# Weight conversion of a hybrid decoder block, queued and emitted between earlier ScalarE and VectorE instructions

## Chip, cores and metric

The kernel runs on all 8 cores of one Trainium2 chip; each core works on its own batch rows and none of them exchange data. The metric is the device time in microseconds of the slowest core, as a median of runs.

## What is computed

One layer of a decoder trunk with two parallel mixer groups, for 8 prompts of 2048 tokens (one per core) and 128 sample sequences of 8 tokens (16 per core, 128 tokens):

```python
xn = rmsnorm(x); proj = xn @ w_in             # 1024 -> 2048: B | C | xc | u
conv = B * causal_depthwise_conv3(C * xc)     # 512 channels
ssm  = GLU(Re(C_ssm h_t) + D*u_t),  h_t = Lbar h_{t-1} + Bbar u_t   # 512 channels, 32 groups, 64 states
x = x + concat(conv, ssm) @ w_out             # 1024 -> 1024
x = x + (silu(rmsnorm(x) @ w_gate) * (rmsnorm(x) @ w_up)) @ w_down  # 1024 -> 2816 -> 1024
y = rmsnorm(x)
```

Inputs and weights are float32. The outputs are y and the new convolution and state caches.

## The kernel before

**Emission.** Instructions are not written to the engines directly: `E` (which is `Prog.emit`) appends each to the list of its engine and derives its semaphore waits from the buffers that it reads and writes. Each engine then runs its list in the order of emission. SP issues the loads, POOL the stores and some memsets.

**Setup and blocks.** First come small parameter loads, the cast of w_glu, and `prep_part1` (called at L618), which derives the state-space matrices with small VectorE instructions on [128, 16] to [128, 512] float32 tiles, PE transposes and ScalarE copies into BLT. Then `do_block` runs five times: first the sample block (`kind == "s"`, 128 tokens), then four prompt blocks of 512 tokens. The order within a block: `norm_transpose`; the projections with w_in (16 tiles); the state-space recurrence and convolution; the state-space output; w_glu; w_out (16 tiles); a norm; gate and up (22 tiles, L981); w_down (44 half tiles, L999); the final norm. In the sample block `load_h0` stands ahead of the norm, 32 small VectorE instructions (L848 to L855) update the sample state, and `prep_part3` builds KT and CH ahead of the state-space output.

**Weights.** All matmuls are in bf16. In the sample block, which runs first, `WStream.get` is called with `first=True`: `stage_cast` loads the float32 tile into one of three staging buffers `STG` (SP, L308), casts it into the ring's buffer on ScalarE (L314, or eight multiplications by the norm's gain at L320) or VectorE (L316, or one multiplication at L323) by turns, and POOL stores the bf16 tile into a scratch tensor in device memory (L348). In the prompt blocks `get` only loads from scratch (SP, L351). The rings are `r_win` (3 buffers of 256 KB), `r_gu` (3 of 512 KB) and `r_w` (6 of 128 KB, for w_out and w_down). `lookahead` requests tiles 2, 2 and 5 ahead of their use:

```python
def lookahead(stream, first, reqs, depth):
    q = [stream.get(first, *reqs[i]) for i in range(min(depth, len(reqs)))]
    for i in range(len(reqs)):
        if i + depth < len(reqs):
            q.append(stream.get(first, *reqs[i + depth]))
        yield q.pop(0)
```

A wait in one engine's list holds all that stands behind it there: SP waits for a staging buffer, which a cast sets free; POOL's store waits for the cast; the cast waits for the load and, through the ring's buffer, for the store of the tile that was there.

Of the kernel before, what the change touches and what calls it, by code (L numbers as in the profile page):

```python
# [17 lines left out]
NF = 22  # L18
# [122 lines left out]
def build_nc():  # L141
# [23 lines left out]
    wout_d = dt_in("wout", [D, D]).ap()  # L165
    wg_d = dt_in("wg", [D, DFF]).ap()
    wu_d = dt_in("wu", [D, DFF]).ap()
    wd_d = dt_in("wd", [DFF, D]).ap()
# [11 lines left out]
    wgu_s = nc.dram_tensor("wgu_s", [NF, 128, 2, 8, 128], BF16, kind="Internal").ap()  # L180
    wd_s = nc.dram_tensor("wd_s", [NF, 128, D], BF16, kind="Internal").ap()
    wout_s = nc.dram_tensor("wout_s", [8, 128, D], BF16, kind="Internal").ap()

    with ExitStack() as st, nc.allow_non_contiguous_dma(reason="small param layouts"):
        P = Prog(nc, st)
        sb = lambda n, s, d=F32: st.enter_context(nc.sbuf_tensor(n, s, d))
        E = P.emit
# [7 lines left out]
        def next_bank(pin=False):  # L195
            while True:
                i = bank_i[0] % 8
                bank_i[0] += 1
                if i not in pinned:
                    break  # L200
            if pin:
                pinned.add(i)
            return banks[i], bbufs[i]

        def unpin(bbuf):
            pinned.discard(bbufs.index(bbuf))

        XB = sb("XB", [128, 4, D]); b_xb = [Buf("xb%d" % t) for t in range(4)]
        SETUPT = sb("SETUPT", [128, 6656])
# [6 lines left out]
        def handover(olds, news):  # L216
            for n in news:
                for o in olds:
                    if o.w is not None and n.r.get(o.w[0], (0, ""))[0] < o.w[1]:
                        n.r[o.w[0]] = (o.w[1], o.w[2])  # L220
                    for k_, (v_, s_) in o.r.items():
                        if n.r.get(k_, (0, ""))[0] < v_:
                            n.r[k_] = (v_, s_)
# [23 lines left out]
        b_cst = Buf("CST")  # L247
        b_tmp = Buf("ssm_tmp")
# [365 lines left out]
            out=CCH[:], in_=bk[:, 0:128].rearrange("p (j k b) -> p j k b", j=4, k=2)),  # L614
          reads=[bb], writes=[b_cch])

        handover([b_cst], [b_tmp])
        prep_part1()  # L618

        XN = sb("XN", [128, D], BF16); b_xn = Buf("xn")  # L620
        XT = ARENA[:, 0:2048].bitcast(BF16).rearrange("p (k c) -> p k c", c=512); b_xt = Buf("XT")
        SS = sb("SS", [128, 8]); b_ss = Buf("SS")
# [23 lines left out]
# [7 lines that stand above are left out]
        r_win = WStream("RWIN", 3, [128, 8, 128])  # L653
        r_gu = WStream("RGU", 3, [128, 2, 8, 128])
        r_w = WStream("RW", 6, [128, 512])
        mixer_bufs = [b_xt] + b_mix + b_zg
        out_ch = [P.chan(), P.chan()]
        osc_ch = P.chan()
        ost_ch = P.chan()
# [13 lines left out]
        def norm_transpose(nt, DST, b_dst, colbase):  # L673
            rmsnorm_stats_all(nt, colbase)
            for t in range(nt):
                E("dve", lambda e, t=t: e.tensor_scalar(  # L676
                    out=XN[:], in0=XB[:, t, :], scalar1=SS[:, colbase + t:colbase + t + 1], scalar2=None,
                    op0=ALU.mult), reads=[b_xb[t], b_ss], writes=[b_xn])
                for hh in range(2):
                    bk, bb = next_bank()  # L680
                    for kk in range(4):
                        k = hh * 4 + kk
                        E("pe", lambda e, bk=bk, kk=kk, k=k: e.matmul(  # L683
                            bk[:, kk * 128:(kk + 1) * 128], lhsT=XN[:, k * 128:(k + 1) * 128], rhs=identb[:, :],
                            start=True, stop=True), reads=[b_xn, b_identb], writes=[bb], signal=(kk == 3))
                    E("act", lambda e, bk=bk, hh=hh, t=t: e.copy(
                        out=DST[:, hh * 4:hh * 4 + 4, t * 128:(t + 1) * 128],
                        in_=bk[:, :].rearrange("p (k c) -> p k c", k=4)), reads=[bb], writes=[b_dst])
# [6 lines left out]
        def do_block(kind, bi):  # L695
            stopat = lambda stg: bidx[(kind, bi)] * 10 + stg >= KSTOP
            first = (kind == "s")
# [88 lines left out]
            if kind == "p":  # L786
# [3 lines left out]
                def l2_group(k):  # L790
# [32 lines left out]
                    for ri in range(2):  # L823
                        E("act", lambda e, ri=ri, ks=ks: e.copy(out=ZB[:, ri, ks, 1:65], in_=v3(WIN[:, ri, :])),  # L824
                          reads=[b_l2], writes=[b_zb])
                        E("dve", lambda e, ri=ri, ks=ks: e.tensor_copy(out=ZP[:, ri, ks], in_=v3(WIN[:, ri, :])[:, :, 63]),
                          reads=[b_l2], writes=[b_zp])
                    unpin(bbe)
                for i_ in range(4):
                    l2_group(i_)  # L830
# [106 lines left out]
            for m in range(4):  # L937
# [8 lines left out]
                E("dve", lambda e, m=m, gi=gi: e.tensor_tensor(out=MIX[:, 4 + m, 0:NT], in0=ZG[:, m, 0:NT], in1=GT[gi][:, 0:NT],  # L946
                                                               op=ALU.mult), reads=[b_zg[m], b_gt[gi]], writes=[b_mix[4 + m]])

            wo_it = lookahead(r_w, first, [(("wo", k, half), (lambda t, k=k, half=half: [(
                t[:, :], wout_d[k * 128:(k + 1) * 128, half * 512:(half + 1) * 512], None)]),  # L950
                wout_s[k, :, half * 512:(half + 1) * 512]) for half in range(2) for k in range(8)], 5)
            for half in range(2):
                accs = [next_bank() for _ in range(nt)]
                for k in range(8):
# [12 lines left out]
            if first:  # L967
                handover([b_ssm, b_tmp, b_bd, b_cst] + b_bl, [b_ht] + b_yo + b_sil + b_gt)
            handover(mixer_bufs, b_actf)
            norm_transpose(nt, HT, b_ht, 4)  # L970
            gu_it = lookahead(r_gu, first, [(f, (lambda t, f=f: [
                (t[:, 0, :, :], wg_d[:, f * 128:(f + 1) * 128].rearrange("(k p) c -> p k c", p=128), G2C[:, :]),
                (t[:, 1, :, :], wu_d[:, f * 128:(f + 1) * 128].rearrange("(k p) c -> p k c", p=128), G2C[:, :])]),
                wgu_s[f, :, :, :, :]) for f in range(NF)], 2)
            for f in range(NF):
                wt, wb = next(gu_it)
                bg, bbg = next_bank()
                bu, bbu = next_bank()
                for gi, (bk, bb) in enumerate(((bg, bbg), (bu, bbu))):
# [7 lines left out]
                E("dve", lambda e, bu=bu, si=si, f=f: e.tensor_tensor(  # L987
                    out=ACT_[:, f * 512:f * 512 + NT], in0=bu[:, 0:NT], in1=SIL[si][:, 0:NT], op=ALU.mult),
                  reads=[bbu, b_sil[si]], writes=[b_actf[f]])
            wd_it = lookahead(r_w, first, [(("wd", f, half), (lambda t, f=f, half=half: [(  # L990
                t[:, :], wd_d[f * 128:(f + 1) * 128, half * 512:(half + 1) * 512], None)]),
                wd_s[f, :, half * 512:(half + 1) * 512]) for half in range(2) for f in range(NF)], 5)
            for half in range(2):
                accs = [next_bank() for _ in range(nt)]
                for f in range(NF):
# [25 lines left out]
        for kind_, bi_ in blocks:  # L1021
            do_block(kind_, bi_)
# [56 lines left out]
```

How the kernel before makes its waits and increments, by code:

```python
                def body(e):  # L120
                    for waits, fn, inc in self.ops[engname]:
                        for k, v in waits:
                            if k in self.final_chans:
                                v = self.final_chans[k].count
                            e.wait_ge(self.sem[k], v)
                        ins = fn(e)
                        if inc is not None:
                            ins.then_inc(self.sem[inc[0]], inc[1])
                    for en, ch in self.finals:
                        if en == engname and ch.count > 0:
                            e.wait_ge(self.sem[ch.key], ch.count)
```

## Time and profile before

| | us |
|---|---|
| median of 3 runs | 1679.58 |
| lowest and highest | 1679.43, 1699.44 |
| the profiled execution, its own time | 1676.4 |
| its span (slowest core, core 1) | 1674.5 |
| spans of the eight cores | 1664.5 to 1674.5 |
| busy in the span: PE, DVE, ACT, POOL | 1056.4, 512.8, 393.8, 75.8 |

The profile shows one execution on its slowest core. Busy times of different engines overlap, so none of them says what sets the time; that is read stage by stage from the windows, the chain of waits and the timelines. "Granted clock" is the share of TensorE's full clock: 1.00 is 2.4 GHz, 0.50 is 1.2 GHz. "DMA share" is the mean busy share of the core's 16 DMA engines. A "releaser" is what ended an engine's idle time.

### The profile page before, as it was taken

Reading aid. Unit: us, or ns where it says so; the run is one execution under the profiler, and the core shown is the slowest. Engines: PE = TensorE matmul, PEld = TensorE weight load, DVE = VectorE, ACT = ScalarE, POOL = GpSimd, SP = SyncE. Lnnn points to the kernel's source line nnn. Section 1 sums busy time; section 2 is a strip of 40 time slices with the busy share of each in tenths; the row PEclk is TensorE's granted clock in tenths of the full one; section 3 lists DMA queues with packets and bytes.
Section 4 is the critical chain, followed back from the end, with each engine's and each line's share of the span. In section 5 each row is a group of like instructions: output and inputs, shape, how many; then the busy total and the mean of one; then the engine's idle time right before and its main releaser. Section 6 shows DMA issues by size and latency. Waiting matters only on the chain.

```text
span 1674.5 us, 22933 instructions; the slowest of 8 cores (1664.5 to 1674.5 us)
## 1 busy us (share of the span) xinstructions
PE 1056.4 (63%) x7740; PEld 576.3 (34%) x7740; DVE 512.8 (31%) x1071; ACT 393.8 (24%) x852; POOL 75.8 (5%) x141
## 2 busy tenths in 40 slices
PE   0175525455434458899177699745969937496992
PEld 0164214222102235344046344322734414173441
DVE  0381382222111772111246211116421113712111
ACT  0125542444213102310311311120231022013101
POOL 0000201100230000000000000000000000000000
PEclk9985557555555679799578899966979977797997
DMA  3105604798873112244321244341124442112442
GB/s 34 35 1 139 188 2 114 225 281 255 262 234 118 32 44 70 88 152 138 120 64 39 70 135 139 104 145 51 44 91 152 143 140 80 45 43 79 153 143 82
DMA packets 157457, 187.30 MB, mean 112 GB/s; under 512 B 27166, under 2 KB 119358, under 8 KB 157280
## 3 DMA queue, kind: packets, MB, share of 16 engines
q1 hardware_dynamic: 147376, 152.98, 31.6%
q0 software_dynamic: 9968, 32.86, 5.0%
q8 instruction: 65, 1.06, 0.3%
q14 instruction: 48, 0.39, 0.1%
HBM read 152.94 MB, written 32.85 MB: 111 GB/s over the span
## 4 chain that ended last, share of the span: by engine, by line
PE 48%; DVE 17%; DMA 16%; ACT 8%; issue 5%; SPq 3%; DVEq 1%; POOL 0%; ACTq 0%; POOLq 0%
PE bank L981 19%; PE bank L999 9%; PE bank L737 4%; DMA STG<-wd 4%; PE bank L896 3%; DMA STG<-wg 3%; PE bank L958 3%; PE bank L907 3%; ACT XN L665 3%; DVE SETUPT L411 2%; DVE L2T L799 2%; DMA STG<-wu 2%; PE bank L683 2%; DMA yp<-SETUPT 2%; DMA XB<-xp 2%
## 5 line engine op out<-in xcount | busy, mean ns | idle before, releaser
L981 PE MATMUL bank<-SETUPT,RGU 128*128 128x512 bf16 (+1 forms) x1760 | 381.8, 367 | 66.2 <-DVE RGU L323 38.9
L981 PEld LDWEIGHTS bank<-SETUPT,RGU 128*128 128x128 bf16 x1760 | 175.3, 104 | 271.8 <-issue 112.1
L737 PE MATMUL bank<-ARENA,RWIN 128*128 128x512 bf16 (+1 forms) x640 | 174.6, 417 | 110.5 <-DVE L2T L799 93.9
L999 PE MATMUL bank<-RW,ARENA 128*128 128x512 bf16 x748 | 178.0, 391 | 46.4 <-ACT RW L314 25.4
L683 PE MATMUL bank<-identb,XN 128*128 128x128 bf16 x272 | 34.4, 305 | 188.5 <-DVE XN L676 183.0
L987 DVE TENSOR_TENSOR ARENA<-bank,SETUPT 128x512 bf16<-128x512 f32 (+1 forms) x110 | 67.0, 610 | 268.7 <-PE bank L981 266.5
L737 PEld LDWEIGHTS bank<-ARENA,RWIN 128*128 128x128 bf16 x640 | 69.4, 112 | 213.5 <-issue 173.8
L999 PEld LDWEIGHTS bank<-RW,ARENA 128*128 128x128 bf16 x748 | 73.3, 98 | 150.1 <-issue 67.3
L665 ACT ACTIVATE XN<-XB 128x1024 bf16<-128x1024 f32 x51 | 53.9, 1056 | 288.3 <-DVE SS L663 269.6
L985 ACT ACTIVATE SETUPT<-bank 128x512 f32<-128x512 f32 (+1 forms) x110 | 58.1, 529 | 240.5 <-PE bank L981 238.8
L683 PEld LDWEIGHTS bank<-identb,XN 128*128 128x128 bf16 x272 | 26.3, 137 | 198.5 <-issue 198.5
L958 PE MATMUL bank<-RW,ARENA 128*128 128x512 bf16 x272 | 65.2, 391 | 22.1 <-DVE RW L316 13.5
L320 ACT ACTIVATE RGU<-STG,G2C 128x128 bf16<-128x128 f32 x176 | 53.6, 388 | 66.9 <-DMA STG<-wg 66.9
L1005 DVE TENSOR_TENSOR XB<-bank,XB 128x512 f32<-128x512 f32 x34 | 21.2, 683 | 137.5 <-PE bank L999 137.5
L824 ACT CAST ZB<-L2T 128x256 bf16<-128x256 f32 x32 | 13.1, 409 | 213.5 <-DVE L2T L822 212.2
L896 PE MATMUL bank<-UB,KT 128*128 128x64 bf16 (+1 forms) x560 | 58.4, 274 | 0.0
L323 DVE TENSOR_TENSOR RGU<-STG,G2C 128x1024 bf16<-128x1024 f32 x22 | 27.0, 1225 | 96.7 <-DMA STG<-wu 96.7
L896 PEld LDWEIGHTS bank<-UB,KT 128*128 128x128 bf16 x560 | 55.4, 115 | 2.4 <-issue 0.3
L1019 POOL DMA_DIRECT2D yp<-SETUPT x16 | 8.6, 536 | 993.0 <-DVE SETUPT L1012 981.8
L958 PEld LDWEIGHTS bank<-RW,ARENA 128*128 128x128 bf16 x272 | 26.6, 98 | 59.7 <-issue 30.6
L473 PE MATMUL bank<-identf,SETUPT 128*128 128x128 f32 x128 | 25.5, 381 | 30.7 <-DVE SETUPT L460 18.3
L907 PE MATMUL bank<-ZB,CH 128*32 128x64 bf16 x1024 | 43.9, 246 | 0.0
(197 smaller groups left out, 964.8 us busy)
## 6 DMA issues: line engine op xcount, KB each, us to landing
RGU<-wgu_s SPq DMA_DIRECT2D x88, 512.0 KB, 3.4
RW<-wd_s SPq DMA_DIRECT2D x176, 128.0 KB, 2.2
RWIN<-win_s SPq DMA_DIRECT2D x64, 256.0 KB, 2.6
STG<-wg SPq DMA_DIRECT2D x22, 512.0 KB, 7.1
STG<-wu SPq DMA_DIRECT2D x22, 512.0 KB, 6.4
wgu_s<-RGU POOLq DMA_DIRECT2D x22, 512.0 KB, 6.8
STG<-wd SPq DMA_DIRECT2D x44, 256.0 KB, 4.0
STG<-w_in SPq DMA_DIRECT2D x16, 512.0 KB, 6.6
```

Of the source, the lines that this page charges most:

```text
L320: E("act", lambda e, k=k: e.mul(out=dst_ap[:, k, :], in_=view[:, k, :], mul=gain[:, k:k + 1]), reads=rd, writes=([kbufs[k]] if kbufs is no ...
L411: Vx(lambda e, o_=o_, a_=a_, c_=c_: e.tensor_tensor(out=o_, in0=a_, in1=c_, op=ALU.mult), [b_src, b_ssm], [b_tmp])
L665: E("act", lambda e, t=t: e.activation(out=XN[:], in_=XB[:, t, :], func=AF.Square, accum_out=SS[:, colbase + t:colbase + t + 1]), reads=[b ...
L683: E("pe", lambda e, bk=bk, kk=kk, k=k: e.matmul(bk[:, kk * 128:(kk + 1) * 128], lhsT=XN[:, k * 128:(k + 1) * 128], rhs=identb[:, :], start ...
L737: E("pe", lambda e, bk=bk, wt=wt, k=k: e.matmul(bk[:, 0:NT], lhsT=wt[:, k, :], rhs=XT[:, k, 0:NT], start=(k == 0), stop=(k == 7)), reads=[ ...
L896: E("pe", lambda e, bk=bk, j=j, tau=tau, s=s: e.matmul(bk[:, s:NT:8], lhsT=KT[:, j, tau, :], rhs=UB[:, j, s - tau:NT:8], start=False, stop ...
L907: E("pe", lambda e, bk=bk, k=k, pr=pr, s=s, ri=ri, last=last: e.matmul(bk[32 * k:32 * k + 32, s:NT:8], lhsT=CH[:, pr, s, ri, :], rhs=zsrc( ...
L958: E("pe", lambda e, bk=bk, wt=wt, k=k, t=t: e.matmul(bk[:, :], lhsT=MIX[:, k, t * 128:(t + 1) * 128], rhs=wt[:, :], start=(k == 0), stop=( ...
L981: E("pe", lambda e, bk=bk, wt=wt, gi=gi, k=k: e.matmul(bk[:, 0:NT], lhsT=wt[:, gi, k, :], rhs=HT[:, k, 0:NT], start=(k == 0), stop=(k == 7 ...
L985: E("act", lambda e, bg=bg, si=si: e.activation(out=SIL[si][:, 0:NT], in_=bg[:, 0:NT], func=AF.Silu), reads=[bbg], writes=[b_sil[si]])
L987: E("dve", lambda e, bu=bu, si=si, f=f: e.tensor_tensor(out=ACT_[:, f * 512:f * 512 + NT], in0=bu[:, 0:NT], in1=SIL[si][:, 0:NT], op=ALU.m ...
L999: E("pe", lambda e, bk=bk, wt=wt, f=f, t=t: e.matmul(bk[:, :], lhsT=ACT_[:, f * 512 + t * 128:f * 512 + (t + 1) * 128], rhs=wt[:, :], star ...
```

## The change

`E` becomes a function around `P.emit`. A list `bg` is filled with 82 calls of `get` with `first=True`: all tiles of w_out, then of gate/up, then of w_down, in this order. It is filled just ahead of prep_part1, whose call moves down behind the definitions of the rings and behind three memsets. While the list isn't empty, every third instruction that is emitted for ScalarE or VectorE (not those that belong to a queued call itself) is followed by one queued call with its load, cast and store. `bg_flush`, ahead of w_out in the sample block, emits what is left. The sample block's three late stages then read their tiles from scratch, as the prompt blocks do (`lookahead(..., False, ...)`). w_in is prepared as before, within the sample block.

```diff
--- before.py
+++ after.py
@@ -204,6 +204,26 @@
 
         def unpin(bbuf):
             pinned.discard(bbufs.index(bbuf))
+
+        bg = []
+        bg_state = {"n": 0, "busy": False}
+        BG_EVERY = 3
+
+        def E(eng, fn, **kw):
+            tok = P.emit(eng, fn, **kw)
+            if bg and not bg_state["busy"] and eng in ("act", "dve"):
+                bg_state["n"] += 1
+                if bg_state["n"] % BG_EVERY == 0:
+                    bg_state["busy"] = True
+                    bg.pop(0)()
+                    bg_state["busy"] = False
+            return tok
+
+        def bg_flush():
+            bg_state["busy"] = True
+            while bg:
+                bg.pop(0)()
+            bg_state["busy"] = False
 
         XB = sb("XB", [128, 4, D]); b_xb = [Buf("xb%d" % t) for t in range(4)]
         SETUPT = sb("SETUPT", [128, 6656])
@@ -614,9 +634,6 @@
             out=CCH[:], in_=bk[:, 0:128].rearrange("p (j k b) -> p j k b", j=4, k=2)),
           reads=[bb], writes=[b_cch])
 
-        handover([b_cst], [b_tmp])
-        prep_part1()
-
         XN = sb("XN", [128, D], BF16); b_xn = Buf("xn")
         XT = ARENA[:, 0:2048].bitcast(BF16).rearrange("p (k c) -> p k c", c=512); b_xt = Buf("XT")
         SS = sb("SS", [128, 8]); b_ss = Buf("SS")
@@ -654,6 +671,32 @@
         r_gu = WStream("RGU", 3, [128, 2, 8, 128])
         r_w = WStream("RW", 6, [128, 512])
         mixer_bufs = [b_xt] + b_mix + b_zg
+
+        def wo_reqs():
+            return [(("wo", k, half), (lambda t, k=k, half=half: [(
+                t[:, :], wout_d[k * 128:(k + 1) * 128, half * 512:(half + 1) * 512], None)]),
+                wout_s[k, :, half * 512:(half + 1) * 512]) for half in range(2) for k in range(8)]
+
+        def gu_reqs():
+            return [(f, (lambda t, f=f: [
+                (t[:, 0, :, :], wg_d[:, f * 128:(f + 1) * 128].rearrange("(k p) c -> p k c", p=128), G2C[:, :]),
+                (t[:, 1, :, :], wu_d[:, f * 128:(f + 1) * 128].rearrange("(k p) c -> p k c", p=128), G2C[:, :])]),
+                wgu_s[f, :, :, :, :]) for f in range(NF)]
+
+        def wd_reqs():
+            return [(("wd", f, half), (lambda t, f=f, half=half: [(
+                t[:, :], wd_d[f * 128:(f + 1) * 128, half * 512:(half + 1) * 512], None)]),
+                wd_s[f, :, half * 512:(half + 1) * 512]) for half in range(2) for f in range(NF)]
+
+        for rq in wo_reqs():
+            bg.append(lambda rq=rq: r_w.get(True, *rq))
+        for rq in gu_reqs():
+            bg.append(lambda rq=rq: r_gu.get(True, *rq))
+        for rq in wd_reqs():
+            bg.append(lambda rq=rq: r_w.get(True, *rq))
+
+        handover([b_cst], [b_tmp])
+        prep_part1()
         out_ch = [P.chan(), P.chan()]
         osc_ch = P.chan()
         ost_ch = P.chan()
@@ -946,9 +989,9 @@
                 E("dve", lambda e, m=m, gi=gi: e.tensor_tensor(out=MIX[:, 4 + m, 0:NT], in0=ZG[:, m, 0:NT], in1=GT[gi][:, 0:NT],
                                                                op=ALU.mult), reads=[b_zg[m], b_gt[gi]], writes=[b_mix[4 + m]])
 
-            wo_it = lookahead(r_w, first, [(("wo", k, half), (lambda t, k=k, half=half: [(
-                t[:, :], wout_d[k * 128:(k + 1) * 128, half * 512:(half + 1) * 512], None)]),
-                wout_s[k, :, half * 512:(half + 1) * 512]) for half in range(2) for k in range(8)], 5)
+            if first:
+                bg_flush()
+            wo_it = lookahead(r_w, False, wo_reqs(), 5)
             for half in range(2):
                 accs = [next_bank() for _ in range(nt)]
                 for k in range(8):
@@ -968,10 +1011,7 @@
                 handover([b_ssm, b_tmp, b_bd, b_cst] + b_bl, [b_ht] + b_yo + b_sil + b_gt)
             handover(mixer_bufs, b_actf)
             norm_transpose(nt, HT, b_ht, 4)
-            gu_it = lookahead(r_gu, first, [(f, (lambda t, f=f: [
-                (t[:, 0, :, :], wg_d[:, f * 128:(f + 1) * 128].rearrange("(k p) c -> p k c", p=128), G2C[:, :]),
-                (t[:, 1, :, :], wu_d[:, f * 128:(f + 1) * 128].rearrange("(k p) c -> p k c", p=128), G2C[:, :])]),
-                wgu_s[f, :, :, :, :]) for f in range(NF)], 2)
+            gu_it = lookahead(r_gu, False, gu_reqs(), 2)
             for f in range(NF):
                 wt, wb = next(gu_it)
                 bg, bbg = next_bank()
@@ -987,9 +1027,7 @@
                 E("dve", lambda e, bu=bu, si=si, f=f: e.tensor_tensor(
                     out=ACT_[:, f * 512:f * 512 + NT], in0=bu[:, 0:NT], in1=SIL[si][:, 0:NT], op=ALU.mult),
                   reads=[bbu, b_sil[si]], writes=[b_actf[f]])
-            wd_it = lookahead(r_w, first, [(("wd", f, half), (lambda t, f=f, half=half: [(
-                t[:, :], wd_d[f * 128:(f + 1) * 128, half * 512:(half + 1) * 512], None)]),
-                wd_s[f, :, half * 512:(half + 1) * 512]) for half in range(2) for f in range(NF)], 5)
+            wd_it = lookahead(r_w, False, wd_reqs(), 5)
             for half in range(2):
                 accs = [next_bank() for _ in range(nt)]
                 for f in range(NF):
```

## Rows read from the trace of the kernel before

**Rows 1.** The page: its first line, DMA shares and GB/s in 40 slices.
```profile
span 1674.5 us, 22933 instructions; the slowest of 8 cores (1664.5 to 1674.5 us)
...
DMA  3105604798873112244321244341124442112442
GB/s 34 35 1 139 188 2 114 225 281 255 262 234 118 32 44 70 88 152 138 120 64 39 70 135 139 104 145 51 44 91 152 143 140 80 45 43 79 153 143 82
```

**Rows 2.** Busy time by window: span, PE, PEld, DVE, ACT, POOL, PEclk, DMA share, GB/s.
```profile
58.00:121.00 63.00, 28.65 (x144) 27.06 (x144) 44.46 (x116) 11.55 (x21) 0.00 (x0) 0.91 0.02 7
...
146.00:195.00 49.00, 31.22 (x384) 15.53 (x384) 11.17 (x44) 40.07 (x136) 8.29 (x15) 0.53 0.78 230
195.00:273.00 78.00, 30.28 (x981) 26.66 (x981) 46.40 (x80) 22.80 (x57) 7.98 (x10) 0.63 0.05 12
273.00:298.00 25.00, 8.93 (x16) 1.71 (x16) 3.78 (x9) 4.20 (x7) 8.78 (x16) 0.50 0.77 223
...
305.00:430.00 125.00, 65.62 (x343) 34.53 (x343) 28.40 (x39) 58.04 (x198) 11.17 (x21) 0.50 0.88 260
430.00:505.00 75.00, 26.71 (x54) 5.45 (x53) 12.18 (x28) 14.15 (x25) 24.51 (x45) 0.50 0.77 237
```

**Rows 3.** Timeline, 48 to 200 us: start us, us, engine line operation [idle before].
```profile
63.90 0.21 ACT L391 ACTIVATE DT<-LDT 128x16 f32<-128x16 f32 x1 [5.12 <-DVE SETUPT L580]
...
121.76 0.17 DVE L386 TENSOR_SCALAR L8I<-T 128x16 f32<-128x16 f32 x1
...
128.39 0.33 SPq L591 DMA_DIRECT2D XB<-h0i  x1
...
146.53 7.11 ACT L320 ACTIVATE RWIN<-STG,G1C 128x128 bf16<-128x128 f32 x24
```

**Rows 4.** Timeline of the late sample stages, 262 to 512 us.
```profile
272.36 1.14 ACT L314 CAST RW<-STG 128x512 bf16<-128x512 f32 x2
...
296.77 0.43 DVE L316 CAST RW<-STG 128x512 bf16<-128x512 f32 x1 [2.49 <-PE bank L958]
...
298.11 0.69 DVE L963 TENSOR_TENSOR XB<-bank,XB 128x512 f32<-128x512 f32 x1 [0.91 <-PE bank L958]
...
504.73 0.69 DVE L1005 TENSOR_TENSOR XB<-bank,XB 128x512 f32<-128x512 f32 x1 [0.84 <-PE bank L999]
...
510.30 2.02 SPq L705 DMA_DIRECT2D XB<-xp  x4
```

**Rows 5.** Chain that ended last, gate/up stage: start us, us, piece.
```profile
330.66 6.90 DMA STG<-wg
...
340.23 6.33 DMA STG<-wu
...
348.10 7.03 DMA STG<-wg
...
418.44 8.96 DMA STG<-wg
```

**Rows 6.** Groups by line, 300 to 512 us: busy us, mean ns, idle before.
```profile
L320 ACT ACTIVATE RGU<-STG,G2C 128x128 bf16<-128x128 f32 x176 | 53.6, 388 | 66.9 <-DMA STG<-wg 66.9
```

**Rows 7.** DMA issues: count, KB each, median us to landing.
```profile
RGU<-wgu_s SPq DMA_DIRECT2D x88, 512.0 KB, 3.4
RW<-wd_s SPq DMA_DIRECT2D x176, 128.0 KB, 2.2
...
STG<-wd SPq DMA_DIRECT2D x44, 256.0 KB, 4.0
...
XB<-xs SPq DMA_DIRECT2D x1, 512.0 KB, 3.8
```

**Rows 8.** Timeline of PE, gate/up and w_down stage.
```profile
348.16 1.01 PE L981 MATMUL bank<-SETUPT,RGU 128*128 128x128 bf16 x8 [2.09 <-DVE RGU L323]
350.82 2.31 PE L981 MATMUL bank<-SETUPT,RGU 128*128 128x128 bf16 x8 [1.65 <-ACT RGU L320]
...
501.25 0.58 PE L999 MATMUL bank<-RW,ARENA 128*128 128x512 bf16 x1 [0.82 <-DVE RW L316]
```

## Prediction

> **What bounds the kernel now.** I read the page first [rows 1]: one execution of 1674.5 us on the slowest core, the eight cores within 10 us of each other, and DMA shares that swing between 0 and 9 in the first twelve slices. The change touches only that first part (the setup and the sample block, up to 510 us, where the first prompt's loads are issued [rows 4]; the four prompt blocks stay as they are), so next comes the table of windows, cut where the stages change [rows 2]. It shows two kinds of stage. In one the DMA engines are nearly idle and a chain of small instructions sets the time: prep_part1 (58 to 121 us, DMA share 0.02) and prep_part3 with the state-space output (195 to 273 us, 0.05). In the other, weights are fetched in float32, cast and written back in bf16, and DMA sets the time: w_in (146 to 195 us, 0.78), w_out (273 to 298, 0.77), gate and up (305 to 430, 0.88), w_down (430 to 505, 0.77). Two timelines give the exact borders [rows 3, 4]. The chain of waits shows how a DMA-bound stage runs [rows 5]: load into a staging buffer, cast, load into it again. A turn with a wg tile takes 9.57 us (330.66 to 340.23), one with a wu tile 7.87, and three such buffers run side by side.
>
> The reader is to see that the work that moves is bound by DMA where it stands now, and that the sample block's matmuls lie under it for nothing. Moving it pays only as far as it lands on time in which DMA was idle.
>
> **The change, part by part.** All 82 preparations (16 of w_out, 22 of gate/up, 44 of w_down halves) leave the three late stages and are queued; every third ACT or DVE instruction emitted from prep_part1 on is followed by one. Where they land is a count over the code. prep_part1 emits 128 ACT and DVE instructions, so 42 preparations: all of w_out, all of gate/up, 4 of w_down. load_h0, the norm and the VX copies emit 16 more: 6. The casts of w_in tiles 1 to 6 and four UB copies: 17. The 32 small DVE instructions of the sample state: 11. Tiles 7 to 9 take the last 6; bg_flush finds the list empty. So nothing reaches prep_part3's idle 78 us; it all lands between 64 us and the end of the w_in stage.
>
> *Price of a preparation, unchanged by the move.* w_out: the first cast starts at 272.36, the last at 296.77: 24.4 us for 16 [rows 4]. Gate/up: 87.78 us for five double turns of one buffer (330.66 to 418.44 in the chain), in which the three buffers serve 15 tiles: 5.85 us each [rows 5]. w_down: 430 to 504.73, 74.7 us for 44, or 1.70 each [rows 4].
>
> *Stage A, prep_part1.* Before: 63.90 to 121.9, 58 us [rows 3]. After: first cast at about 66 us, then 24.4 + 22 × 5.85 + 4 × 1.70 = 24.4 + 128.7 + 6.8 = 160 us, to 226. DVE has 44.5 us of its own there [rows 2] and takes on 22 casts of at most 1.5 us (7.87 less the load's 6.33 [rows 5]) and ten shorter ones; ACT has 11.6 us [rows 2] and takes on 54 us of multiplications [rows 6]. Neither fills 160 us, so the preparation chain hides beneath the loads. Two queues are lengthened: on SP the loads of h0r and h0i, which had nothing in front of them, now stand behind 64 staging loads, and POOL's six memsets behind 15 stores. Both are needed only when DVE gets there, itself behind the same casts. The BLT copies on ACT read a product made one round earlier, so a waiting copy seldom holds up a cast; I add nothing. Change: **+104 us**.
>
> *Stage B, load_h0 and the norm.* Before: 121.9 to 146.5, 24.6 us, a chain of transposes and one load (h0i, issued at 128.39) [rows 3]. The six preparations (10 us of loads) fit in its waits. But the first w_in tile, loaded ahead before, now waits for a staging buffer, and a load of 512 KB lands in 3.8 us at the least [rows 7]. **+4.**
>
> *Stage C, the w_in stage.* Before: 146.5 to 195, 49 us. It gains 34 preparations of w_down, 34 × 1.70 = 57.8 us, and two more tiles that had been loaded ahead (49/16 = 3.05 each): **+64**. Two corrections cancel, and I add neither. In tiles 2 and 8 the third queued load takes that tile's own staging buffer, so the eighth multiplication waits for a load issued after the seventh, some 4.0 us as a w_down load lands [rows 7]: +8. And a share of 0.78 against gate/up's 0.88 leaves room that mixed loads may fill: a tenth of 107 us, −10.
>
> So the w_out stage begins 104 + 4 + 64 = 172 us later; prep_part3 and what follows, up to it, are untouched.
>
> *The late stages, now a reload.* The bf16 copies have to be read back: 16 × 128 KB, 22 × 512 KB and 44 × 128 KB, 19.4 MB that before were in SBUF once cast. Only the sample's own matmuls hide this. Gate/up: eight 128-column matmuls in a burst take 1.01 us at a granted clock of 0.50 [rows 2, 8], the lower level of 1.2 GHz, so 2.0 us for a tile's 16. The ring has three buffers: 0.33 us for SP to issue a load (h0i's [rows 3]), 3.4 to land [rows 7], 2.0 of matmuls, over three, is 1.9. I take 2.1: 46 us instead of 125, **−79**. w_down and w_out: one 512-column matmul a tile, 0.58 us [rows 8]; six buffers, (0.33 + 2.2 + 0.58)/6 = 0.52. I take 0.6: 26 for 74.7, **−48**; and 9.6 and a microsecond of start for the 25.7 between 272.36 and 298.11, **−15**. A reload of 82 us in all, and 142 saved. From below: at the upper clock level the matmuls halve and the ring gives (3.73 + 1.0)/3 = 1.6, with 0.45 a tile for the small ones: 35 + 20 + 8 = 63 us. From above: 2.31 us for a burst that kept pace with casts [rows 8] would be 4.6 a tile; as nothing paces it any more I go no further than 2.8, 98 us in all.
>
> The Trainium skill ("DMA: Bandwidth & Descriptors", Specifications) gives about 358 GB/s as what memory supplies to one core. By that figure alone an estimate of the reload is 54 us, and the sum would end near zero. The trace shows less, 225 to 281 GB/s, in the slices where loads by turns fill the DMA engines [rows 1].
>
> **Sum.** 172 − 142 = **+30 us**. The profiled execution took 1676.4 us with a span of 1674.5; it becomes 1706. The median of the runs is 3.2 us above it: **1709 us**, 1.8% slower. In other words, the change hides 58 us of prep_part1 and 10 us in stage B, and pays 82 us of reload and some 16 of lost prefetch and of starts. A measurement of this kernel tells about 2%, 34 us, from no change, so this lies just inside.
>
> **Rivals.**
>
> *A. As summed, +15 to +33 us (within 2%).* Every price is a row of the same work. Chance 0.47.
>
> *B. ACT and DVE hold each other up: slower by over 2%.* A cast that waits for its load holds the preparation instruction behind it, and one that waits for PE holds the next cast, so a staging buffer stands idle. Each idle microsecond per gate/up tile is 22 us; 34 preparations in stage C at 2.2 instead of 1.7 are 17. It decides from 4 us on above my sum, 0.2 us per gate/up tile; at half a microsecond in both it is 11 + 17 more, +58, 1738. Against it: DVE and ACT have twice the time they need. Chance 0.43, because the sum stands so close to the border.
>
> *C. The loads run faster than they did: faster by over 2%.* Slices reach 281 GB/s [rows 1]; gate/up's 34.6 MB at that rate is 5.6 us a tile, −6; w_down at a full DMA share, 0.77 × 1.70 = 1.31 each, −17; the gaps of stage C −10; the lower reload −19. All together −22, 1657: still within 2%. To pass −34 the w_in casts (ACT 40 of 49 us [rows 2]) would have to run under w_down's loads as well, some 20 us more. Chance 0.06.
>
> *D. Only the reload is cheap, 63 us: +11, 1690.* For it: the clock stands at 0.50 while matmuls wait for casts, and dense ones may raise it. Against: the ring's 3.4 us. Also within 2%. Chance 0.04. (The page's figure stands for the same case.)
>
> **How the numbers follow.** Likeliest: 1709; A's own range is 1695 to 1713. Faster 0.06 (C), same 0.51 (A and D, and the part of C that stays within), slower 0.43 (B). The range for 8 in 10 goes from C without the gaps and without the last term, −42 to 1668, to B at half a microsecond with the upper reload, 1754.
>
> **What would show it.** Right: DMA share of 0.8 or more from about 66 to 226 us, with prep_part1's small DVE chain spread over all of it; w_in casts from about 255 to 367; prep_part3's idle DMA after that, as long as before; then the reload, gate/up in about 46 us, and the first prompt load at about 540. Wrong: a share near 0.6 in the first 220 us (B); prep_part3 before 340 (C); gate/up's reload under 36 us (D) or over 60. The prompt blocks' 1164 us must not move by more than a few; if they do, something that I left out acts on them.

## The result, and the profile after

| | before | changed |
|---|---|---|
| median of 10 runs, us | 1688.41 | 1736.81 |
| lowest, us | 1676.86 | 1719.03 |
| the profiled execution, us | 1676.4 | 1736.35 |
| its span, slowest core, us | 1674.5 | 1734.8 |

The ratio is 1.0257, 95% interval 1.0203 to 1.0311: about 43 us slower, in the means of the executions in the faster of the kernel's two states, from which the ratio is taken (the medians above lie 48 us apart). The forecast was +30 us with "within 2%" as the likeliest case. The direction holds, and so does the mechanism in the main; the sum was too small by a third, and that carried the result over the border.

The page of the changed kernel, first line, DMA share and GB/s in 40 slices of 43 us, to be read beside [rows 1]:

```profile
span 1734.8 us, 22886 instructions; the slowest of 8 cores (1713.0 to 1734.8 us)
...
DMA  3488865762066311234431124441123434202442
GB/s 33 125 240 247 237 196 152 219 203 75 11 198 212 122 32 44 68 99 151 116 127 49 46 94 148 143 153 56 43 67 130 141 97 138 73 6 95 150 143 88
```

The idle slices that stood among the first five of before are filled from the second on (125, 240, 247, 237 GB/s). But the next idle stretch, prep_part3, is still there; it has only moved, from slice 6 and the ends of its neighbours (195 to 273 us) to slices 10 and 11, and a new busy stretch follows it, the reload.

The windows of the changed kernel, cut at its own stage borders (columns as in [rows 2]; w_out in prep_part1, gate/up in prep_part1, load_h0 and the norm, w_in with w_down, prep_part3 and output, reload):

```profile
65.00:98.00 33.00, 1.31 (x7) 1.21 (x6) 15.20 (x53) 6.76 (x13) 10.34 (x20) 1.00 0.66 180
98.00:239.00 141.00, 29.45 (x128) 27.61 (x128) 57.62 (x78) 62.61 (x193) 12.69 (x24) 0.57 0.85 243
239.00:274.00 35.00, 14.96 (x72) 14.57 (x72) 6.11 (x27) 6.80 (x12) 5.93 (x11) 0.50 0.45 130
274.00:400.00 126.00, 33.06 (x382) 15.48 (x382) 17.51 (x61) 52.26 (x155) 26.47 (x49) 0.50 0.68 208
400.00:474.00 74.00, 30.79 (x983) 26.92 (x982) 43.23 (x72) 21.48 (x54) 7.49 (x9) 0.59 0.04 9
474.00:568.00 94.00, 57.56 (x420) 34.59 (x420) 12.55 (x37) 12.30 (x33) 0.48 (x1) 0.70 0.67 200
```

Gate/up's preparation runs at a DMA share of 0.85, close to the 0.88 of its old stage [rows 2]. The w_in stage has 126 us where it had 49, at a share of 0.68, less than before. And 94 us of reload stand at the end.

The chain of waits of the changed kernel shows the two ends of this (start us, us, piece; short pieces between these lines are left out), its start and a part of the reload:

```profile
62.75 3.58 PE bank L628 x16
66.64 0.46 issue
67.10 1.82 DVE VX L659
68.96 0.38 issue
69.34 1.79 DVE ZB L661
71.27 0.19 DVE TH L402
71.53 0.22 ACT MAG L411
```

```profile
504.12 4.31 DMA RGU<-wgu_s
508.43 0.24 issue
508.67 1.07 PE bank L1021 x16
509.81 5.18 DMA RGU<-wgu_s
515.24 1.88 PE bank L1021 x16
517.19 4.81 DMA RGU<-wgu_s
522.24 1.86 PE bank L1021 x16
```

The first shows what "behind three memsets" in the change comes to: 4.6 us of VX and ZB memsets (66.64 to 71.27, with their issue) now stand in front of prep_part1's chain. The second is the reload at work, as one of the ring's three buffers sees it: a load of 4.3 to 5.2 us, its tile's sixteen matmuls in 1.1 to 1.9 us, and then the next load into it.

### The profile page after: what moved, and what is told of

The parts are those of the page before. It is cut to its first block, busy times and chain, and to the rows that moved or that the text cites. A ratio compares the mean times of both kernels' runs of the same rounds, so it can differ in the third digit from the quotient of the medians.

```text
span 1734.8 us, 22886 instructions; the slowest of 8 cores (1713.0 to 1734.8 us)
## 1 busy us (share of the span) xinstructions
PE 1017.1 (59%) x7740; PEld 572.3 (33%) x7740; DVE 511.2 (29%) x1068; ACT 397.7 (23%) x855; POOL 75.2 (4%) x141
## 4 chain that ended last, share of the span: by engine, by line
PE 47%; DMA 20%; DVE 14%; ACT 9%; issue 5%; SPq 4%; DVEq 1%; POOL 0%; ACTq 0%; POOLq 0%
PE bank L1021 19%; PE bank L1037 9%; DMA STG<-wg 5%; PE bank L780 4%; PE bank L1001 3%; PE bank L939 3%; DMA STG<-w_in 3%; PE bank L950 3%; ACT XN L708 3%; DVE L2T L842 2%; DMA STG<-wd 2%; DMA RGU<-wgu_s 2%; PE bank L726 2%; DMA STG<-wu 2%; DMA XB<-xp 2%
## 5 line engine op out<-in xcount | busy, mean ns | idle before, releaser
L1021 PE MATMUL bank<-SETUPT,RGU 128*128 128x512 bf16 (+1 forms) x1760 | 343.9, 361 | 22.9 <-DMA RGU<-wgu_s 17.1
L1021 PEld LDWEIGHTS bank<-SETUPT,RGU 128*128 128x128 bf16 x1760 | 167.4, 103 | 198.6 <-issue 38.3
L1037 PE MATMUL bank<-RW,ARENA 128*128 128x512 bf16 x748 | 172.0, 388 | 7.6 <-DMA RW<-wd_s 7.3
L1037 PEld LDWEIGHTS bank<-RW,ARENA 128*128 128x128 bf16 x748 | 73.3, 98 | 105.2 <-issue 21.9
L493 PE MATMUL bank<-identf,SETUPT 128*128 128x128 f32 x128 | 29.4, 424 | 127.2 <-DVE SETUPT L434 67.8
L493 PEld LDWEIGHTS bank<-identf,SETUPT 128*128 128x128 f32 x128 | 27.6, 327 | 128.8 <-issue 128.8
L1001 PE MATMUL bank<-RW,ARENA 128*128 128x512 bf16 x272 | 63.0, 389 | 6.1 <-DMA RW<-wout_s 3.0
L340 ACT ACTIVATE RWIN<-STG,G1C 128x128 bf16<-128x128 f32 x128 | 40.3, 388 | 32.0 <-DMA STG<-w_in 31.5
```

The lines of the kernel that those rows point to most:

```text
L340: E("act", lambda e, k=k: e.mul(out=dst_ap[:, k, :], in_=view[:, k, :], mul=gain[:, k:k + 1]), reads=rd, writes=([kbufs[k]] if kbufs is no ...
L493: E("pe", lambda e, b_=b_, src=src, j=j: e.matmul(b_[:, j * 128:(j + 1) * 128], lhsT=src[:, 4 * j:4 * j + 4, :].rearrange("p k c -> p (k c)"),
L1001: E("pe", lambda e, bk=bk, wt=wt, k=k, t=t: e.matmul(bk[:, :], lhsT=MIX[:, k, t * 128:(t + 1) * 128], rhs=wt[:, :], start=(k == 0), stop=( ...
L1021: E("pe", lambda e, bk=bk, wt=wt, gi=gi, k=k: e.matmul(bk[:, 0:NT], lhsT=wt[:, gi, k, :], rhs=HT[:, k, 0:NT], start=(k == 0), stop=(k == 7 ...
L1037: E("pe", lambda e, bk=bk, wt=wt, f=f, t=t: e.matmul(bk[:, :], lhsT=ACT_[:, f * 512 + t * 128:f * 512 + (t + 1) * 128], rhs=wt[:, :], star ...
```

## The experiments

All runs below have one table in common: the stages of one profiled execution of each, as a mean over its eight cores (for "later" over cores 4 to 7). The borders are the start of prep_part1's first instruction (the ScalarE write of DT), of the first w_in cast, of the KT memset of prep_part3, of the first matmul of w_out, gate/up and w_down, and the issue of the first prompt load. The columns with "at" are times from the start, the others durations, all in us:

```
kernel       prep1 at  w_in at   w_in  prep3+out  w_out+norm  gate/up  w_down+norm  prompt at   ratio (95% interval)
before           64.9    143.8   54.4       72.4        33.2    125.3         79.1      508.1
changed          64.7    266.7  130.7       68.5        18.3     47.6         32.8      564.8   1.0257 (1.0203-1.0311)
serial           68.6    390.6   54.7       68.9        18.2     47.2         32.4      612.0   1.0557 (1.0483-1.0630)
every1           64.7    343.0   54.5       68.3        18.6     47.8         32.8      565.0   1.0231 (1.0149-1.0312)
between          69.0    269.2  121.4       68.5        18.8     47.3         32.3      557.5   1.0208 (1.0102-1.0314)
noload           64.3    266.4  126.3       68.5        14.5     21.9         15.4      512.9   0.9960 (0.9914-1.0006)
later            64.5    250.0   54.1      103.1        18.8     47.8         34.3      508.1   0.9929 (0.9885-0.9972)
fit44            64.1    166.7   52.5      103.4        17.6    106.3         33.8      480.3   0.9776 (0.9695-0.9858)
fit32            69.1    172.7   53.4       83.1        18.4    106.1         46.2      480.0   0.9778 (0.9700-0.9855)
fit9             73.9    196.0   53.2       81.9        17.9     94.9         45.3      489.1   0.9799 (0.9713-0.9885)
fit0             65.0    152.3   55.2       83.9        18.2    128.7         46.6      484.9   0.9799 (0.9744-0.9854)
before_stg4      70.1    150.2   51.7       72.7        29.3    119.3         71.6      494.8   0.9867 (0.9811-0.9922)
after_stg4       69.2    252.2  119.0       68.5        18.4     47.9         33.8      539.8   1.0134 (1.0064-1.0204)
fit32_stg4       65.2    164.4   51.8       76.0        18.0    100.2         43.6      454.0   0.9623 (0.9552-0.9693)
```

The column "prep1 at" is there because on two cores of serial, between, fit32, before_stg4 and after_stg4, on four of fit9, and on cores 0 to 3 of "later" (left out for that), prep_part1 starts some 17 us late, through nothing that the change touches: SP takes longer over the small parameter loads. In before_stg4, core 2 and core 4:

```profile
30.89 13.51 SPq L291 DMA_DIRECT2D SETUPT<-cr  x16
44.19 18.88 SPq L291 DMA_DIRECT2D SETUPT<-cr  x16
```

So the kernels are compared by the durations, or by times counted from "prep1 at".

Theory 1 is the prediction's: a preparation is DMA work that only changes place, free where DMA was idle, and its tile has to be read back afterwards. Theory 2 is rival B: interleaving makes ScalarE, VectorE and the staging buffers hold each other up, and that is the cost.

**serial: no interleaving at all.**

```diff
+        bg_state["busy"] = True
         prep_part1()
+        bg_flush()
```

> All 82 preparations are emitted in one go behind prep_part1; nothing is interleaved. Theory 1 (the loads are DMA work that only changes place; what the change gains is the idle DMA time it covers): prep_part1's 58 us and some 10 us in load_h0 and the norm are uncovered again, and the w_in stage loses the 16 us or so of waits that it has beyond the loads: 40 to 55 us slower than the changed kernel, ratio to before 1.045 to 1.06. Theory 2 (interleaving makes the engines hold each other up, and that eats the gain): without interleaving it is no slower than the changed kernel, ratio 1.00 to 1.025.

Measured 1.0557, within theory 1's band. The w_in stage is back at 54.7 us, but it starts at 390.6 us. From prep_part1's start to the KT memset serial takes 390.6 + 54.7 − 68.6 = 376.7 us, the changed kernel 266.7 + 130.7 − 64.7 = 332.7: the interleaving as a whole is worth 44 us and costs nothing net. Theory 2 as a whole falls.

**every1: the same work, all of it in prep_part1.**

```diff
-        BG_EVERY = 3
+        BG_EVERY = 1
```

> One preparation behind every ScalarE or VectorE instruction instead of every third: all 82 lie within prep_part1, none among load_h0, the norm and the w_in casts. Theory 1: the 10 us covered in load_h0 and the norm are lost, the waits in the w_in stage (about 16 us) won: within 10 us of the changed kernel, ratio to before 1.015 to 1.03. Theory 2, with the blocking in the w_in stage: 25 us or more faster than the changed kernel, ratio 1.01 or less; with the blocking in prep_part1: slower than the changed kernel by over 10 us.

Measured 1.0231, the first theory's band. 40 preparations have gone from the norm and the w_in stage into prep_part1, and prep_part3 begins at 343.0 + 54.5 = 397.5 us, against 266.7 + 130.7 = 397.4. That the two agree so closely is luck, because unlike things cancel. On the one side, the w_in stage has lost its 18 us of waits (130.7 against 54.4 + 57.8 of loads), and the last gate/up cast comes 5 us sooner. On the other, load_h0 and the norm hide no loads, and the 82 preparations are used up before prep_part1 ends: the last queued cast ends at 302.5 us on the mean core, and prep_part1's chain runs on to 322.2 with DMA idle, as on core 6 (columns as in [rows 2]):

```profile
310.00:327.00 17.00, 12.01 (x66) 11.09 (x66) 12.73 (x32) 4.11 (x8) 0.00 (x0) 0.70 0.00 1
```

What every1 does show for theory 1 is the price. With a preparation behind every instruction, gate/up's casts follow each other at 5.91 us a tile and w_down's at 1.78 us a half (first cast to last, mean of eight cores); in their old stages, by the same measure, it is 5.81 and 1.71, in serial 5.92 and 1.85, and for gate/up in the changed kernel 6.10.

**between: w_in's eight casts not interrupted.**

```diff
-                    bg_state["busy"] = True
-                    bg.pop(0)()
-                    bg_state["busy"] = False
+                    bg_state["due"] += 1
+                    bg_due()
...
+                    own = not bg_state["busy"]
+                    if own:
+                        bg_state["hold"] = True
                     for k in range(8):
...
+                    if own:
+                        bg_state["hold"] = False
+                        bg_due()
```

> The changed kernel, but a preparation that falls due within the eight casts of a w_in tile waits until the eighth is emitted. Same loads, same casts, same counts. Theory 1: within 8 us of the changed kernel, ratio to before 1.02 to 1.03. Theory 2 with its place in the split w_in casts (the eighth cast of a tile stands behind a w_down load): the w_in stage loses the excess of 16 us over its loads, ratio 1.01 to 1.018.

The w_in stage is 121.4 us against 130.7, half of its excess. In time, 1.0208 against 1.0257 with intervals of a hundredth to either side does not settle whether that is a gain; it lies at the lower edge of theory 1's band and outside theory 2's. The 9 us are an upper bound besides: noload below has the changed kernel's code up to the end of this stage, and its stage took 126.3 us. What remains in "between", 121.4 − 54.4 − 57.8 = 9 us, is not the split casts.

**noload: the reload's loads left out.**

```diff
-                else:
+                elif first is False:
                     E("sp", lambda e: e.dma_start(out=t[:], in_=scratch_ap), ...
-            gu_it = lookahead(r_gu, False, gu_reqs(), 2)
+            gu_it = lookahead(r_gu, None if first else False, gu_reqs(), 2)
```

(The same for w_out and w_down.)

> The changed kernel, but the sample block's w_out, gate/up and w_down stages don't load their tiles back: they multiply with whatever stands in the ring's buffers, so the sample's output is not the reference's. Theory 1: the reload costs 90 us as its ring of loads sets the pace; without it PE's matmuls remain, 22 to 44 us for gate/up, 19 to 26 for w_down, 8 for w_out: 15 to 40 us faster than the changed kernel, ratio to before 1.002 to 1.017. Rival (the matmuls alone set these stages' time): no change, ratio 1.026.

Measured 0.9960, 50 us less than the changed kernel, more than expected; the three reload stages together take 51.8 us for 98.7, so 47 of it is theirs. The chain of waits of this run, gate/up and w_down:

```profile
483.71 21.07 PE bank L1021 x352
504.83 9.46 PE bank L1037 x43
```

All 352 matmuls of gate/up in 21.07 us, 60 ns each, and w_down's in 9.5. The granted clock of that window is 0.92 and then 1.00, against 0.77 and 0.65 in the changed kernel's windows:

```profile
483.00:505.00 22.00, 21.24 (x353) 21.14 (x355) 6.17 (x22) 7.95 (x24) 0.00 (x0) 0.92 0.01 3
505.00:515.00 10.00, 9.27 (x43) 4.02 (x41) 1.49 (x3) 0.00 (x0) 0.00 (x0) 1.00 0.00 0
```

```profile
493.00:540.00 47.00, 29.64 (x336) 26.86 (x336) 6.13 (x21) 7.53 (x23) 0.00 (x0) 0.77 0.73 228
541.00:568.00 27.00, 19.40 (x53) 4.70 (x50) 0.98 (x2) 0.28 (x1) 0.00 (x0) 0.65 0.65 186
```

So the loads set the reload's pace: gate/up takes 47.6 us with them and 21.9 without. In the changed kernel's gate/up window they land in 4.8 us at the median, not in the 3.4 of [rows 7]:

```profile
RGU<-wgu_s SPq DMA_DIRECT2D x19, 512.0 KB, 4.8
```

Whether it is the ring's size or the rate of DMA that keeps them at this pace was not tested; no run has a larger ring.

**later: w_down moved into prep_part3 instead of the w_in stage.**

```diff
-        for rq in wd_reqs():
-            bg.append(lambda rq=rq: r_w.get(True, *rq))
+        def queue_wd():
+            for rq in wd_reqs()[:44]:
+                bg.append(lambda rq=rq: r_w.get(True, *rq))
+            BG_EVERY[0] = 2
...
         prep_part1()
+        bg_flush()
...
             if first:
+                queue_wd()
                 prep_part3()
+                bg_flush()
```

> w_out and gate/up are queued in prep_part1 as in the changed kernel (what is left is emitted at its end); the 44 of w_down are queued in prep_part3, behind every second instruction, where DMA was idle. Nothing is queued in load_h0, the norm or the w_in stage. Theory 1 (a preparation costs its load time except where it lands on idle DMA): the w_in stage falls back to 54 us from 131, R1 starts some 10 us earlier, prep_part3 and the state-space output grow from 69 to about 85 to 90 us: 65 us faster than the changed kernel, ratio to before 0.98 to 0.995. Theory 2 (interleaving itself costs): prep_part3's chain is held up by w_down's casts by as much as is gained, ratio 1.00 to 1.025.

Measured 0.9929, 56 us less than the changed kernel (0.0328 of 1698). The w_in stage is back at 54.1; prep_part3 with the output grows from 68.5 to 103.1 us, where 85 to 90 had been expected. So of 75 us of loads, 40 were hidden and 35 were not. The windows of core 6 of this run, prep_part3 and the output behind it, where the DMA share was 0.05 [rows 2]:

```profile
305.00:370.00 65.00, 7.93 (x448) 7.20 (x448) 36.20 (x66) 21.27 (x47) 21.97 (x41) 0.50 0.71 215
370.00:405.00 35.00, 19.34 (x519) 17.78 (x520) 13.07 (x24) 11.64 (x25) 4.41 (x8) 0.70 0.34 96
```

**fit44, fit32, fit9, fit0: only as much as fits.** All keep a part of the tiles in their old stages, prepared there as before the change; fit44 is "later" with

```diff
-        for rq in gu_reqs():
+        for rq in gu_reqs()[:6]:
...
-            gu_it = lookahead(r_gu, False, gu_reqs(), 2)
+            gu_it = lookahead(r_gu, 6 if first else False, gu_reqs(), 2)
```

and one preparation behind every fifth instruction of prep_part1; the others change the numbers: fit32 has 32 instead of 44 w_down halves, one behind every third instruction, fit9 nine and fit0 no gate/up tiles, behind every fourth and seventh.

> Only as much as the idle DMA time holds: w_out and 6 gate/up tiles in prep_part1 (one behind every fifth instruction), all 44 of w_down in prep_part3 (every second); the other 16 gate/up tiles are prepared in their own stage as before the change. Theory 1: prep_part1 and what follows end 10 to 15 us later than before, prep_part3 20 us later, w_out's stage 15 us shorter, gate/up 106 us for 125, w_down 33 for 79: 45 us faster than before, ratio 0.965 to 0.98. Theory 2: no faster than before, ratio 1.00 or more.

> As fit44, but only the first 32 w_down halves are queued in prep_part3, behind every third instruction; the last 12 are prepared in their own stage. Theory 1: 32 x 1.7 = 54 us fit the 54 us of prep_part3's chain, which grows by 5 us instead of 20; w_down's stage is 12 x (1.7 - 0.6) = 13 us longer: within 8 us of fit44, ratio 0.965 to 0.985. Theory 2: ratio 1.00 or more.

> As fit32, but 9 gate/up tiles in prep_part1, one preparation behind every fourth instruction. Theory 1: three more tiles are 17.6 us of loads in prep_part1 against 3 x (5.85 - 2.1) = 11 us saved later; prep_part1's 58 us are already full with 24 + 35 us, so it is 0 to 8 us slower than fit32, ratio 0.97 to 0.99.

> As fit32, but no gate/up tile in prep_part1, only the 16 of w_out, one behind every seventh instruction. The six gate/up tiles cost prep_part1 and the norm about 20 us in fit32 against 19 saved in their stage (125 to 106). Theory 1, with prep_part1's 58 us of idle DMA: 24 us of w_out leave 34 unused, so fit0 is 10 to 15 us slower than fit32, ratio 0.98 to 0.99. If the idle time in prep_part1 can't be used beyond w_out, the same as fit32 or faster, ratio 0.97 to 0.98.

0.9776, 0.9778, 0.9799, 0.9799: all in or at their bands, all faster than before, by 34 to 38 us of 1698, and not to be told from each other. Two things can be read from the stages. prep_part3 hides 40 us of loads whether 54 us are queued (fit32: 83.1 − 68.5 = 14.6 more, 5 expected) or 75 (fit44: 34.9 more, 20 expected). Filling it to the brim gains nothing: twelve more halves cost 20 us there and save 12 later. And six gate/up tiles in prep_part1 make the way from its start to the first w_in cast longer by (172.7 − 69.1) − (152.3 − 65.0) = 16 us and save 128.7 − 106.1 = 23 in their own stage. To the first prompt load fit32 is ahead of fit0 by 9 us, counted from prep_part1's start, near the 10 to 15 that I had expected. (The "about 20 us" in fit0's expectation had been read from fit32 with its two late cores.) Three more tiles (fit9) cost 18 and save 11, as priced. prep_part1's idle 58 us did not take 59 us of loads: fit32 hides some 35 there, where "later" hid 47. About 7 of these 12 us lie at the start: behind every fifth instruction the first cast comes 6.6 us after prep_part1's first instruction, in "later" 0.1 us after it. The rest is open.

**before_stg4, after_stg4, fit32_stg4: a fourth staging buffer.** It shares its memory with OSC and takes its place in the turn from the first load after w_glu's.

```diff
-        OSC = sb("OSC", [16, 1024]); b_osc = Buf("OSC")
+        STG.append(sb("STG3", [128, 1024]))
+        OSC = STG[3][0:16, :]
+        b_osc = Buf("OSC")
+        b_stgs.append(b_osc)
...
-            i = stg_i[0] % 3
+            i = stg_i[0] % 3 if stg_i[0] < 4 else stg_i[0] % 4
```

> The kernel before with a fourth staging buffer (it shares its memory with OSC), else unchanged. If the DMA engines set the pace of a preparation (their share is 0.88 in gate/up, 0.77 in w_down), the stages stay within 5%: ratio to before 0.99 to 1.00. If the turn of load, wait and cast in three buffers does, gate/up's 125 us fall towards 110 and w_down's 79 towards 60: ratio 0.975 to 0.985.

> The changed kernel with the fourth staging buffer. If DMA sets the pace: the w_in stage keeps its 131 us, ratio to before 1.02 to 1.03. If the buffers' turns do (a buffer that waits for a late cast holds SP and all loads behind it): the w_in stage loses its 18 us above the loads and prep_part1's part some 10, ratio 1.005 to 1.012.

> fit32 with the fourth staging buffer. DMA sets the pace: as fit32, ratio 0.97 to 0.985. The turns do: 15 to 25 us faster than fit32, ratio 0.96 to 0.968.

0.9867, 1.0134 and 0.9623. In before, gate/up goes from 125.3 to 119.3 us and w_down with the last norm from 79.1 to 71.6: between the two cases. The gate/up window of before_stg4:

```profile
305.00:420.00 115.00, 59.67 (x316) 31.58 (x315) 29.62 (x43) 54.75 (x177) 12.32 (x23) 0.50 0.94 267
```

The share is 0.94 now and the time hardly shorter, so DMA is nearly all of gate/up's limit; the turns of three buffers cost the rest. In the changed kernel 1.0134 lies between the two cases as well. Counted from prep_part1's start to the first prompt load, the buffer gains 18 us in before and 29 in the changed kernel, where the first w_in cast comes 19 us earlier and the w_in stage takes 11.7 less. That would fit turns that are held up longer there, by casts that stand behind other work, and would give that part of theory 2 a size: 11 us. But it is one execution of each; in the timed runs the buffer gains 22 us in one and 21 in the other, each with an interval of some 10 us to either side, so the difference is not shown.

fit32_stg4 beats both kernels: 0.9623, 64 us below before and 26 below fit32, about as expected if the buffers' turns set the pace.

## Why the prediction was right or wrong

The forecast named the right account (+172 ahead of w_out, −142 behind it) and put it at +30. Against the means of eight cores:

| step | forecast | measured |
|---|---|---|
| stages A and B, to the first w_in cast | +108 | 266.7 − 143.8 = +123 |
| stage C, w_in | +64 | 130.7 − 54.4 = +76 |
| prep_part3 and output | 0 | −4 |
| late stages, prepared before and read back now | −142 | 98.7 − 237.6 = −139 |
| sum, to the first prompt load | +30 | +57 |

The prompt blocks take 1160 us of the mean core against 1162 before, so the whole change is in the sample block. Over the timed runs the difference is 43 us, in the profiled executions 55 on the mean core. The profiled execution of before, 1676.4 us, was faster than all ten timed ones (1676.86 to 1699.44); the forecast of 1709 us started from it and from a median of three runs, 9 us under the median of ten.

**The step that failed is the size of stages A to C**: +172 in the sum, +199 measured (123 + 76). Two terms of it were put at nothing, the memsets ahead of prep_part1 and, in stage C, a wait of 8 us that was set against a gain of 10. The reload, the mechanism and the order of the terms hold.

*Stage A and B, 15 us short.* The price of gate/up was nearly right: 131.1 us from the first cast to the last on the mean core, 128.7 forecast. What I left out stands ahead of it: its first cast comes at 98.4 us, where the sum had 90. Two things lie in these 8 us. The memsets that prep_part1 was moved behind cost its chain 4.6 us; I had described that move and priced it at nothing. They ran under load_h0's transposes before, at 122 to 126 us, where PE was the chain; VectorE then still waited 2 us for PE (timeline of the kernel before):

```profile
121.31 7.00 PE L594 MATMUL bank<-identf,XB 16*128 16x16 f32 x32
122.31 1.82 DVE L642 MEMSET VX<- 128x2112 f32 x1 [0.38 <-issue]
124.56 1.79 DVE L644 MEMSET ZB<- 128x2080 bf16 x1 [0.38 <-issue]
128.42 0.42 DVE L598 COPY H<-bank 128x256 f32<-128x256 f32 x1 [2.07 <-PE bank L594]
```

That is the cover that I should have asked for. In the changed kernel the loads feel the memsets because ScalarE's second w_out cast stands in its list behind MAG, which waits for them (its timeline):

```profile
71.53 0.21 ACT L411 ACTIVATE MAG<-AA 128x16 f32<-128x16 f32 x1 [5.76 <-DVE TH L402]
71.66 0.60 ACT L334 CAST RW<-STG 128x512 bf16<-128x512 f32 x1
```

And the first gate/up load of some 6 us could not be hidden by a norm, as it was in its old stage. No run moves the memsets back, so how the 8 us divide is not shown. The rest is some 2 us of the chain behind the last cast, and 2.7 us because the rows were of core 1, whose w_in starts later than the mean core's. (The "3.8 us at the least" of stage B was not the least of [rows 7] either, which have 3.4 for another load of 512 KB.)

*Stage C, 12 us short.* Here I had named a wait of +8 (an eighth cast behind a load issued after the seventh) and let a gain of −10 cancel it, because mixed loads might fill DMA's gaps. They did not: the share fell from 0.78 to 0.68. The chain of waits of the changed kernel shows a reason (short pieces left out):

```profile
288.49 6.32 DMA STG<-w_in
294.89 0.64 ACT RWIN L340 x2
295.68 0.62 ACT RW L334
296.30 1.77 ACT RWIN L340 x6
298.14 0.33 SPq L328
298.56 6.91 DMA STG<-w_in
```

A w_in load, two of its casts, a w_down cast, the other six, and only then SP gets the buffer back and issues the next w_in load: a turn of 10 us for one w_in tile and some three halves, 3.05 + 3 × 1.70 = 8.2 by my prices. It is rival B, in one place, at 2 us a turn. "between" removes the split and recovers at most 9 of the 18 us by which the stage exceeds 54.4 + 57.8 (5 against the 126.3 of noload, whose stage has the same code); the fourth buffer recovers 7 to 12. The other half is not settled.

*The reload, 3 us off.* 47.6 us for gate/up (46 forecast). Not right was how it comes about: I took 2.0 us of matmuls at the lower clock as the larger term, and the loads as just below. The matmuls take 1.0 us when nothing holds them (21.07 us for 22 tiles in noload), and the loads set the pace.

*The rivals.* B's number, 1738, is what was measured (1736.81), but the half microsecond more per gate/up tile that B put into it is not: it is 0.2 to 0.3 (6.10 us in the changed kernel, 5.92 in serial, 5.81 in before). What there is of B besides is the cast held behind MAG in stage A and the 2 us a turn in stage C. How much of the 27 us that stages A to C lack is B's altogether is not settled. C and D had no share. The sum stood 4 us from the border, and I still named "within 2%" as likelier than "slower". Every term left out (memsets, first loads, waits) was of one sign, and I had set the only other one, a gain, against the only wait that I had found.

*What would show it.* Predicted and seen: a DMA share of 0.8 or more through prep_part1 (0.85 from 98 to 239 us, but 0.66 ahead of that, where the memsets are); prep_part3's idle time as long as before; a reload of gate/up in about 46 us (47.6). Predicted and missed: w_in casts from 255 to 367 (267 to 392), the first prompt load at 540 (565).

## What to carry to other kernels

In these runs a transfer that was moved earlier was hidden only by time in which the DMA engines had been idle; on DMA time in use it just queued, at about the price that it had before (in every1 5.91 us for a gate/up tile, 5.81 in its old stage). So measure the idle stretches first, queue no more than they hold, and leave the rest where the matmuls lie beneath it: with 16 + 6 + 32 preparations in two idle stretches the kernel is 2% faster than before, with all 82 between prep_part1 and the end of the w_in stage it is 2.6% slower. Count on a part of an idle stretch, not on all of it: here some 40 of 54 us in prep_part3, and 35 to 47 of 58 in prep_part1. Ask also what an instruction that is moved along was hidden under: three memsets that had cost nothing did cost something ahead of the new chain. And where a change converts once and reads back, the read-back is a new stage to be priced as such: here 47 us of loads over 52 us of matmuls and norms that used to be free.

## What the runs showed of the hardware that was not expected

At a DMA share of 0.94 a core's queues moved only 267 GB/s in gate/up's mix of 512-byte rows in and stores out (the window of before_stg4), and the reload, which has no stores beside it, 228 at 0.73. The Trainium skill gives about 358 GB/s per core in "DMA: Bandwidth & Descriptors" (Specifications); over no stage's window here was that reached. The estimate of 54 us for the reload that is worked out from it is near the 47 us that noload took off. But the reload stages lasted 99 us with their matmuls and norms. The chain above shows each of the ring's buffers taking its turn of load and matmuls; that these turns and not the rate set the pace is likely at a share of 0.73, and not shown.

TensorE's clock was the other: the sample block's late matmuls ran at a granted clock of 0.50 in before, waiting for casts, 0.65 and 0.77 while waiting for loads, and 0.92 to 1.00 when nothing held them, and 352 matmuls of 128 columns took 21 us instead of the 44 that I had taken from bursts at the lower level.
